# A decoder trunk: expert queries computed head by head, with the last query pieces placed among the first 32 expert tiles

## What was changed

- The queries are computed head by head: a piece holds two chunks of one head's 256 columns, so four pieces give one head (32 pieces in all), and the scores of a head, for both blocks of tokens, follow one piece into the next head. The bank of PSUM named `pq` now holds one head, and the query buffer four heads.
- Eighteen pieces come ahead of the first tile; the other fourteen come one after each pair of tiles. The first 32 tiles (two steps) are unrolled and use seven slots until the last query is done; slot 7 now lies over the activations, slots 5 and 6 where the old query buffer was. From tile 32 on all eight slots go round as before.
- The second block of tokens adds into a second accumulator, two of the projection banks; the first one's sum is added to `x` after the fourth tile of step 8.
- The VectorE selection of head 0 has one subtraction (rest of a piece) between its parts, in place of two. The dot product writes its products over the tile's own first half and reads `xn` itself; the copy `x_now` goes.
- The semaphores are no longer advanced at the start, and the tests count from zero.

The core of the diff (the waits of the panel loads, changed in their counting alone, are left out):

```diff
+FIRST = 2
+FIRST_TILES = FIRST * TOPK
+QUARTERS = 4
+HEAD_PIECES = HEADS * QUARTERS
+STRAIGHT = 18
+LO_FIRST = 8
+def first_slot(n):
+    return (n - 24) % 7 if n < FIRST_TILES - 1 else 7
...
-        tiles = [cols(2048 * i, 2048) for i in range(5)] + [cols(A0 + 2048 * i, 2048) for i in range(2)] \
-            + [cols(2048 * 5, 2048)]
+        tiles = [cols(2048 * i, 2048) for i in range(5)] + [cols(W0, 2048), cols(W0 + 2048, 2048), cols(A0, 2048)]
...
+        sums = [pair[:, :], banks[:, 2 * BW:4 * BW]]
...
 TensorE
-                for q in range(4):
-                    column_panel(l, PQ_PANEL + q, (f"pq{2 * q}", f"pq{2 * q + 1}"), turns=None if q else "nF",
-                                 second=(lambda: both_scores(q - 1)) if q else None)
-                both_scores(3)
+                def head_piece(t):
+                    h, quarter = t // QUARTERS, t % QUARTERS
+                    wh, wl = piece(l, PQ_PANEL + h // 2, QUARTERS * (h % 2) + quarter)
+                    if quarter == 0:
+                        queries[h] = open_unit(l, f"pq{h}")
+                    for cc in range(2):
+                        c = 2 * quarter + cc
+                        wait_turned(l, None if h else "nF", c)
+                        for j in range(2):
...
+                            if cc == 0 and j == 0:
+                                ins.then_inc(piece_started, 1)
...
+                for t in range(STRAIGHT):
+                    head_piece(t)
+                    if t and t % QUARTERS == 0:
+                        head_scores(t // QUARTERS - 1)
+                open_sums(0)
+                for g in range(FIRST_TILES // GROUP):
+                    for n in range(GROUP * g, GROUP * (g + 1)):
+                        expert_tile(0, n // TOPK, n % TOPK, first_slot(n))
+                    t = STRAIGHT + g
+                    if t < HEAD_PIECES:
+                        head_piece(t)
+                    if t % QUARTERS == 0:
+                        head_scores(t // QUARTERS - 1)
...
 VectorE
+                e.wait_ge(rstd_ready, l * ROOTS + 6)
+                ffn_rows(0)
                 wait_proj_out(e, l, "sc0")
                 top_halves(0)
-                rests(l, PQ_PANEL + 1, 4, 6)
+                head_rests(l, 8, 9)
                 top_halves_rest()
-                rests(l, PQ_PANEL + 1, 6, 8)
+                head_rests(l, 9, 10)
                 top_halves_second()
-                rests(l, PQ_PANEL + 2, 0, 2)
+                head_rests(l, 10, 11)
                 top_pairs(0)
...
+                head_rests(l, 13, 14)
                 top_experts(0)
+                head_rests(l, 14, STRAIGHT - 1)
+                ffn_rows(1)
...
+                    u = tiles[slot][:, 0:D]
+                    ins = e.tensor_tensor_reduce(u, xn[:, b, :], u, 1.0, 0.0, ALU.mult, ALU.add, dots[:, s, j:j + 1])
...
+                for n in range(FIRST_TILES):
+                    i, j = n // TOPK, n % TOPK
+                    expert_dot(0, i, i, j, first_slot(n), sum(first_slot(m) == first_slot(n) for m in range(n + 1)))
+                    next_step(i, i, j, i + 1)
+                    g = n // GROUP
+                    if n % GROUP == GROUP - 1 and g == 0:
+                        head_rests(l, STRAIGHT + 2, STRAIGHT + 3)
+                    if n % GROUP == GROUP - 1 and g >= 2 and STRAIGHT + 1 + g < HEAD_PIECES:
+                        head_rests(l, STRAIGHT + 1 + g, STRAIGHT + 2 + g)
...
 ScalarE
+                def head_highs(l, t0, t1):
+                    for t in range(t0, t1):
+                        n = PQ_PANEL * PIECES + t
...
+                        e.wait_ge(piece_started, l * SPLITS + n + 1)
+                        e.activation(w_hi[:, n % WSLOTS, :].rearrange("p (c n) -> p c n", c=2), head_panel(t),
+                                     ACT.Copy).then_inc(w_hi_ready, 1)
...
+                for g in range(FIRST_TILES // GROUP):
+                    i = g // (TOPK // GROUP)
+                    expert_group(i, i, g % (TOPK // GROUP), held=GROUP * g >= SLOTS)
+                    t = STRAIGHT + g
+                    if (t - 1) % QUARTERS == 0 and t // QUARTERS > 4:
+                        scores_out(t // QUARTERS - 1)
+                    if t % QUARTERS == 0:
+                        queries_out(t // QUARTERS - 1)
+                    if t + 3 < HEAD_PIECES:
+                        head_highs(l, t + 3, t + 4)
...
 GpSimd
+                for n in range(FIRST_TILES):
+                    i, j = n // TOPK, n % TOPK
+                    if j == 0:
+                        e.wait_ge(expert_ready, l * TOPS + i + 1)
+                        e.nop(nofuse=True)
+                    if first_slot(n) == 7:
+                        wait_proj_done(e, l, "pq7")
+                    elif n >= 7:
+                        e.wait_ge(tile_used, l * TILES + n - 6)
+                    gather(i, j, first_slot(n))
```

More of the change, by code:

```diff
@@ L82 @@
         + [f"vm{i}" for i in range(4)] + [f"co{i}" for i in range(4)] + [f"xo{i}" for i in range(4)]
-        + [f"{kind}{i}" for q in range(4) for kind, i in (("pq", 2 * q), ("pq", 2 * q + 1), ("sc", q), ("sc", 4 + q))])
+        + [f"{kind}{h}" for h in range(8) for kind in ("pq", "sc")])
 TRANS = [k + str(i) for k, n in (("nA", 4), ("qk", 4), ("a", 4), ("s", 2), ("o", 2), ("mT", 4), ("m", 4),
@@ L97 @@
 TOPS = STEPS + 1
+FIRST = 2
[6 more added lines that the diff above has]
+    return (n - 24) % 7 if n < FIRST_TILES - 1 else 7
+FIRST_USES = [sum(first_slot(n) == s for n in range(FIRST_TILES)) for s in range(SLOTS)]
+SLOT_USES = [u + (TILES - FIRST_TILES) // SLOTS for u in FIRST_USES]
 def trunk(nc, x_in, mem_in, pos_in, stream, keys_in, params_in, consts_in, g_final, experts, out):
@@ L290, in wait_panel, with wait_lo, head_panel @@
             e.wait_ge(panel_in[k % PSLOTS], (l * len(range(k % PSLOTS, PANELS, PSLOTS)) + k // PSLOTS + 1) * 16)
+        def wait_lo(e, l, n):
+            e.wait_ge(w_lo_ready, l * SPLITS + n + 1)
+        def head_panel(t):
+            h, c = t // QUARTERS, 2 * (t % QUARTERS)
+            rows = panels[:, (PQ_PANEL + h // 2) % PSLOTS, :].rearrange("p (c n) -> p c n", c=KC)
+            return rows[:, c:c + 2, (h % 2) * T:(h % 2 + 1) * T]
         def turned(unit):
@@ L431, in full_panel, with column_panel @@
                 rows_times(l, k, 0, KC, units, hi, lo, turns)
-            def column_panel(l, k, units, hi=act_hi, lo=act_lo, turns=None, second=None):
+            def column_panel(l, k, units, hi=act_hi, lo=act_lo, turns=None):
                 ps = {}
                 for c in range(KC):
-                    if second and c == 1:
-                        second()
                     wait_turned(l, turns, c)
@@ L664, in both_scores @@
[L664 to L669, removed]
-                for q in range(4):
-                    column_panel(l, PQ_PANEL + q, (f"pq{2 * q}", f"pq{2 * q + 1}"), turns=None if q else "nF",
-                                 second=(lambda: both_scores(q - 1)) if q else None)
-                both_scores(3)
-                with e.Fori(0, NB) as b:
-                    e.wait_ge(acc_free, l * NB + b + 1)
+                queries = {}
@@ new lines, in head_piece @@
+                def head_piece(t):
[7 more added lines that the diff above has]
+                        for j in range(2):
+                            o = queries[h][:, j * T:(j + 1) * T]
+                            w = slice(cc * T + j * P, cc * T + (j + 1) * P)
+                            ins = e.matmul(o, wh[:, w], act_hi[:, c, :], start=c == 0 and j == 0, stop=False,
+                                           skip_group_check=True)
+                            if cc == 0 and j == 0:
+                                ins.then_inc(piece_started, 1)
+                            e.matmul(o, wh[:, w], act_lo[:, c, :], start=False, stop=False, skip_group_check=True)
+                            ins = e.matmul(o, wl[:, w], act_hi[:, c, :], start=False, stop=c == KC - 1,
+                                           skip_group_check=True)
+                    if quarter == QUARTERS - 1:
+                        ins.then_inc(proj_done, 1)
@@ new lines, in head_scores @@
+                def head_scores(h):
+                    ps = open_unit(l, f"sc{h}")
+                    if h == 0:
+                        e.wait_ge(keys_in_s, l * 16 + 16)
+                    wait_proj_out(e, l, f"pq{h}")
+                    for b in range(NB):
+                        for p in range(2):
+                            o = (2 * b + p) * NK
+                            ins = e.matmul(ps[:, o:o + NK], peer_qT[:, h % 4, p * T + b * P:p * T + (b + 1) * P],
+                                           keys[:, (2 * h + p) * NK:(2 * h + p + 1) * NK], start=True, stop=True)
+                    ins.then_inc(proj_done, 1)
@@ L680, in _, with open_sums, expert_tile @@
+                def open_sums(b):
                     for h in range(2):
```

(165 more changed lines are left out.)

92 lines of the change are left out of this document (38 added, 54 removed).

## The computation

```python
def peer_ffn(x, w_pq, sub_keys, peer_u, peer_v):
    q = jnp.einsum('bsd,dhk->bshk', x, w_pq).reshape(B, S, PEER_HEADS, 2, PEER_HALF)   # 8 heads, 2 x 128
    sc = jnp.einsum('bshpk,hpnk->bshpn', q, sub_keys)                                  # 128 keys in each half
    s_top, i_top = lax.top_k(sc, PEER_TOPK)                                            # 16 of 128, twice
    cand = (s_top[..., 0, :, None] + s_top[..., 1, None, :]).reshape(..., 16 * 16)
    cand_idx = (i_top[..., 0, :, None] * N_KEYS + i_top[..., 1, None, :]).reshape(..., 16 * 16)
    f_s, f_pos = lax.top_k(cand, PEER_TOPK)                                            # 16 of 256
    e_idx = jnp.take_along_axis(cand_idx, f_pos, axis=-1)
    gates = jax.nn.softmax(f_s, axis=-1)
    # for each block of 128 tokens, each token's 8 x 16 experts:
        ub = peer_u[ib]; a = gelu(einsum('td,ted->te', xb, ub))
        vb = peer_v[ib]; out = einsum('te,ted->td', a * gb, vb)
```

## Where the time went without the edit

| What | Value |
|---|---|
| Median of three runs | 2076.89 us |
| The profiled execution, its own time | 2076.43 us |
| Its span in the profile | 2074.6 us |
| Granted TensorE clock, mean | 0.989 |
| TensorE busy | 1712.9 us, 83% |
| VectorE busy | 1408.0 us, 68% |
| ScalarE busy | 906.1 us, 44% |
| GpSimd busy | 642.2 us, 31% |
| Gathers (software queue), share of the 16 DMA engines' span | 62.5%, 536.90 MB |
| Chain that ended last: TensorE, DMA, VectorE | 42%, 33%, 13% |

### Profiler output for the unedited kernel

How to read it: one execution, slowest core, us unless ns; L and a number is a source line. 1 busy time by engine, 2 the same in 40 slices (tenths; PEclk the granted TensorE clock), 3 DMA queues, 4 the chain that set the end, 5 groups by cost and what they waited for, 6 DMA issues and landing times.

```text
span 2074.6 us, 23473 instructions
## 1 busy us (share of the span) xinstructions
PE 1712.9 (83%) x6332; PEld 1031.9 (50%) x6336; DVE 1408.0 (68%) x3153; ACT 906.1 (44%) x2237; POOL 642.2 (31%) x529
## 2 busy tenths in 40 slices
PE   8999999977777687777799999998777777777775
PEld 6787988732222232222277879886322222322222
DVE  5578655766776676677666786467677677767766
ACT  5565555433334334333365655554333433433332
POOL 0000000255544455455300000003454544545452
PEclk9999999999999999999999999999999999999999
DMA  7444443699999999999954435347999999999996
GB/s 278 163 183 163 163 183 122 243 418 422 422 422 422 422 396 422 422 422 422 422 216 159 169 146 202 139 163 306 421 422 422 422 422 399 423 422 422 422 422 284
DMA packets 85102, 670.81 MB, mean 323 GB/s; under 512 B 9904, under 2 KB 10032, under 8 KB 11312
## 3 DMA queue, kind: packets, MB, share of 16 engines
q0 software_dynamic: 73728, 536.90, 62.5%
q1 hardware_dynamic: 11168, 132.12, 16.9%
q10 hardware_dynamic: 144, 0.98, 0.1%
HBM read 668.92 MB, written 1.05 MB: 323 GB/s over the span
## 4 chain that ended last, share of the span: by engine, by line
PE 42%; DMA 33%; DVE 13%; issue 5%; ACT 4%; DVEq 1%; ACTq 1%; POOL 0%; POOLq 0%; SPq 0%
DMA arena<-experts,expert 32%; PE pair L690 9%; DVE arena L1196 7%; PE mm L422 7%; PE mm L425 7%; PE mm L426 7%; PE mm L448 3%; PE mm L452 3%; PE mm L453 3%; ACT arena L1515 1%; DVE top_ix L830 1%; ACT weight L1509 1%; PE mm L640 1%; PE pair L618 1%; PE mm L660 1%
## 5 line engine op out<-in xcount | busy, mean ns | idle before, releaser
L690 PE MATMUL pair<-arena 128*128 128x512 f32 x2048 | 954.4, 610 | 315.8 <-ACT arena L1515 315.6
L1196 DVE CUSTOM_DVE_ANT_0 arena<-arena 128x1024 f32<-128x1024 f32 x512 | 627.7, 1226 | 342.7 <-DMA arena<-experts,expert 305.4
L1550 POOL DMA_INDIRECT arena<-experts,expert x512 | 629.3, 1229 | 708.3 <-PE pair L690 565.2
L690 PEld LDWEIGHTS pair<-arena 128*128 128x128 f32 x2048 | 372.7, 191 | 896.2 <-ACT arena L1515 518.9
L717 DVE TENSOR_TENSOR w_lo<-panels,w_hi 128x512 fp32r<-128x512 f32 x464 | 313.3, 690 | 200.4 <-ACT w_hi L1261 198.6
L1261 ACT ACTIVATE w_hi<-panels 128x512 fp32r<-128x512 f32 x464 | 290.5, 631 | 274.5 <-PE mm L422 202.8
L1505 ACT ACTIVATE gelu<-dots 128x2 f32<-128x2 f32 x256 | 52.1, 204 | 745.3 <-DVE dots L1196 745.3
L1527 POOL TENSOR_TENSOR rstd<-var,half 128x2 f32<-128x2 f32 (+2 forms) x13 | 12.7, 976 | 716.4 <-DVE var L709 436.7
L422 PE MATMUL mm<-w_hi,act_hi 128*128 128x512 f32 x512 | 203.5, 397 | 0.0
L425 PE MATMUL mm<-w_lo,act_hi 128*128 128x512 f32 x512 | 201.2, 393 | 0.0
L426 PE MATMUL mm<-w_hi,act_lo 128*128 128x512 f32 x512 | 201.0, 393 | 0.0
(11 more groups left out here) (177 smaller groups left out, 1536.5 us busy)
## 6 DMA issues: line engine op xcount, KB each, us to landing
panels<-stream SPq DMA_DIRECT2D x56, 2048.0 KB, 7.8
arena<-experts,expert POOLq DMA_INDIRECT x512, 12.0
panels<-stream SPq DMA_DIRECT2D x4, 1024.0 KB, 7.3
params<-params_in SPq DMA_DIRECT2D x2, 1728.0 KB, 17.4
arena<-mem_in SPq DMA_DIRECT2D x2, 1024.0 KB, 10.4
arena<-keys_in SPq DMA_DIRECT2D x2, 1024.0 KB, 10.9
x<-x_in SPq DMA_DIRECT2D x1, 1024.0 KB, 5.4
out<-xn SPq DMA_DIRECT2D x2, 512.0 KB, 2.7
```

The source lines that it names most:

```text
L690: ins = e.matmul(pair[:, h * BW:(h + 1) * BW], diag[:, j % SLOTS, :], tiles[j % SLOTS][:, D + h * BW:D + (h + 1) * BW], start=False, stop= ...
L1196: ins = e.tensor_tensor_reduce(products, x_now, tiles[j % SLOTS][:, 0:D], 1.0, 0.0, ALU.mult, ALU.add, dots[:, s, j:j + 1])
L1550: e.indirect_dma_start(tiles[j % SLOTS], None, experts, bass.IndirectOffsetOnAxis(expert[:, s, j:j + 1], 0)) \
```

## Expected

The prediction took the gathers' DMA transfers to bound each layer's expert part from about 410 us. A likeliest saving of 10.7 us a layer, taken as 12.5, twice, from 2076.9 gave 2052 us, range 2036 to 2066.

## Timing with the edit

Slower: a run takes 0.52% more time than it did.

The changed kernel takes 2089.66 us (median of five runs, 2087.45 to 2091.55), beside 2077.97 us for the kernel before in runs taken with it. The ratio is 1.0052, with a 95% interval of 1.0037 to 1.0068: 0.5% slower, clear of the noise, where 2052 us was forecast.

What follows compares the result with a forecast made beforehand.

Steps and rivals of the forecast that it cites:

- The bound: From about 410 us to the end of each layer's expert part, gathers set the pace: 2.485 us a tile.
- The early start: The first gather of the first layer starts near 367 us instead of 379.83, and seven gathers go out at once.
- The ring: Within the first 32 tiles: TensorE's pair, ScalarE's split, then gelu, weights and diagonal; about 5.95 us, against 4.97 by DMA.
- the start of that ring: The first pair of tiles starts near 376.7 us, after the gather, two dot products and 1.34 us.
- Five tiles behind gather 31: Gather 31 waits for the last query, near 459 us; five tiles later is 474, and 220 more end at 1020.5.
- likeliest sum: The saving per layer in the likeliest case, 10.7 us; 12.5 us was taken for DMA idling less.
- The second accumulator: At the boundary between the blocks of tokens, it saves a stall of about 3 us, already in the sum.
- Twice: The saving of 12.5 us comes in each of two layers, taken from 2076.9 us.
- The way to the slower side: VectorE's work stretches the cycle to 6.9 us; queries end near 473, gathers near 1035: 2085 us; slower had chance 0.05.

## Afterwards

### Why the prediction was wrong

The main cause of the measured outcome: the first expert gather starts 13 us earlier in the first layer (12 us in the second, counted from its first query matmul), but within the first 32 tiles TensorE and ScalarE take turns in a serial ring of 5.65 us for two tiles, where the transfers need 4.97, and the 32nd gather waits 10.2 us more for the last query. Together these use up the lead and more. With ScalarE's split of the query pieces put one pair later the kernel took 2070.4 us, with tile 31 gathered into a free panel buffer 2075.0, and with both 2057.9, against 2089.7 for the change as it is (the kernel before: 2078.0 beside the changed kernel, 2075.8 beside the others). The two faults cost some 30 us (31.7 between the medians, 29 by each one's ratio to the kernel before beside it); the rest of the change is worth 18 us.

- **The bound was read rightly.** The gathers set the pace, at 2.485 us a tile; after the change the transfers are at 422 GB/s again from 480 us on.
- **The early start was sized rightly.** Forecast for the first gather: near 367 us. Measured: 366.48, with seven gathers issued at once.
- **The ring was seen, and its plain cycle sized slightly too long.** Forecast: some 5.95 us for two tiles and a piece, for the reason that ScalarE splits a piece only once TensorE has begun one, and does the gelu of the next pair behind that. Measured: 5.65 us. From the first pair to the end of the last query the forecast had 82 us, the trace has 82.7 (383.62 to 466.35). That the two agree so well is partly luck: only four of the fourteen cycles take 5.65 us, the last three take 4.87, as ScalarE has nothing left to split, and three take 7.06 to 7.72, by the lower clock, a table load and the scores, which the forecast did not have.
- **The step that failed is the start of that ring, and in it the landing of the first tile.** The forecast set the first pair at 376.7 us; it came at 383.62. The forecast's sum leaves 5.9 us from the first issue to the first tile (376.7 less 1.34 and two dot products of 1.23, from 367). Measured:

```profile
366.48 1.28 POOL L1654 DMA_INDIRECT arena<-experts,expert  x1 [17.53 <-DVE expert L940]
...
377.25 1.23 DVE L1264 CUSTOM_DVE_ANT_0 arena<-xn,arena 128x1024 f32<-128x1024 f32 x1 [6.04 <-DMA arena<-experts,expert]
...
379.73 1.23 DVE L1264 CUSTOM_DVE_ANT_0 arena<-xn,arena 128x1024 f32<-128x1024 f32 x1 [1.25 <-DMA arena<-experts,expert]
```

  The first tile took 10.8 us, 4.9 more than the sum allowed; the second came 2.48 us behind it and not 1.23, which is 1.25 more; and the load of the gelu table, 1.28 us, stood at nothing. Less the 0.5 us by which the gather went out earlier, that is the 6.9 us. The 4.9 us are about the size of a weight panel that is on its way at that time. From 366.48 to 377.23 us the two kinds of DMA queue moved (packets, MB, share of the 16 engines):

```profile
q1 hardware_dynamic: 144, 2.10, 51.4%
q0 software_dynamic: 215, 1.63, 36.2%
```

  The first is the panel, 5.0 us at 422 GB/s; the second is the gathers. In the kernel before that panel had come in by 372 us, ahead of the first gather at 379.83: it is the early start itself that laid the gathers over it. No run moved the panel, so this share is read from the bytes and not shown by an experiment. The 6.9 us went straight into the end of the last query (466.35 instead of 459) and into gather 31 behind it. TensorE had nothing to do from about 373 to 383 us (3.47 us busy in the window from 370 to 380), which the forecast didn't see either: with 24 pieces ahead of the first tile, instead of 18, the kernel took 2065.3 us.
- **What follows was mis-sized too.** Five tiles behind gather 31 were to land at 474 us; the sixth gather from there landed at 485.5 (472.56 + 12.91), so about 483 for the fifth, 9 us late. The last gather landed at 1033.31 instead of 1020.5. And the forecast took 12.5 us a layer where its own likeliest sum gave 10.7: for the other 1.8 us it had no row.
- **The second accumulator brought nothing that lasts.** The stall at the boundary is gone (422 GB/s from 720 to 740 us instead of 353). But gathers 120 to 160 are 101.64 us apart and were 102.37, and gathers 160 to 240 take 200.85 us instead of 198.86. The forecast booked 3 us; 0.7 came, and 2.0 went. Why the second block's tiles come 1% slower was not tried.
- **"Twice" failed, and the larger part of the miss lies there.** The first layer ends 2.1 us later than before (first transpose of the next, 1040.99 against 1038.93), and the other 13.1 of the 15.2 us of span come later. From there to the second layer's first query matmul it is 336.19 us against 332.48: TensorE runs the same 1692 matmuls, and its busy time is 3.70 us longer, at a granted clock of 0.98 instead of 0.99. The lower of TensorE's two clock levels, 1.2 GHz, costs time where TensorE sets the pace. The remaining 9.4 us come in the second layer's expert part, by the same two faults: ScalarE waits 38.3 us in front of eleven splits, gather 31 waits 10.2 us. Gather 31 is issued 126.8 us behind the first query matmul, in the kernel before 114.6; in the first layer it was 123.3 and 118.0. So the kernel before was faster in the second layer than in the first, and the changed one slower: its first tile took 12.1 us, with 2.62 MB of other loads beside it instead of 2.10, and the first queries ran at the lower clock (granted 0.54 from 1377 to 1380 us). Inside the ring, too, a pair that began at the lower level took 5.40 us instead of 3.70 (granted 0.50 from 422 to 424 us, 0.99 behind that, after TensorE had stood idle for 1.95 us). All this adds to the loss and is not its cause, since with both faults mended the clock was the same (0.976) and the time some 30 us less. No run held the clock fixed.
- **The way to the slower side that was named** (VectorE stretching the cycle to 6.9 us, 2085 us) isn't what happened: VectorE waits for tiles for 20 us of that stretch. That the time came near it (2089.7) is chance: the way was another, by the late start of the ring and by what was lost behind the first layer.

### What to carry to other kernels

When two pipelines are laid into one another, write down for every engine what stands behind each wait in its queue: a split that was harmless in its own pipeline held up the urgent gelu here, and one place further back in the queue was worth 16 to 19 us. An early transfer is worth only the slots it can fill, until something uses them up; so the order to check is first the landing of the first tile, under all transfers that run beside it (here a weight panel that an early start no longer lets pass first), then the cycle, then every buffer whose last reader lies in the other pipeline. Trying such a sum at three places of one constant (18, 24, 32 pieces ahead: 2089.7, 2065.3, 2074.3 us) shows quickly whether the interleaving pays.

### What the runs showed of the hardware

- The first of seven gathers of 1 MB issued one behind the other was in use 10.8 us after its issue, with a load of 2.10 MB beside it, and the second 2.48 us later. By then 1.63 MB of gathers had been moved, so the six behind it account for 0.58 MB (1.4 us at 422 GB/s) and the load for 5.0 us. In the second layer, beside 2.62 MB, it took 12.1 us.
- A DMA share near 1 need not be the full rate. From 500 to 520 us the share is 1.01, and the 16 engines move 1157 packets, 0.28 us for each; from 440 to 460 us, where gathers go out late, the share is still 0.99, with 1023 packets of 0.31 us and 375 GB/s. Why a packet takes longer there was not tried.
- A switch of ScalarE's function in the ring costs 1.30 us in all: between exp and gelu the table load took 1.28 us and gelu began 1.30 us after the load's start, as the rows below show (start, us, what; ScalarE at 418 us). The Trainium skill ("ScalarE: Activation LUTs", What ACT_TABLE_LOAD costs) has 1283 ns for the load, which the trace agrees with, and a drain of about 1380 ns on top of it, which isn't seen here.

```profile
417.96 1.28 ACT L1608 ACT_TABLE_LOAD   x1
...
419.26 0.20 ACT L1608 ACTIVATE gelu<-dots 128x2 f32<-128x2 f32 x1
```

- The profiled executions of all kernels with the change have a mean clock of 0.975 to 0.980, with or without pieces between the tiles, against 0.989 before. What lowers it was not tried.
